# Memory attentions: squares added over feature tiles on VectorE before the all-ones products on TensorE

## What was changed

VectorE adds the squares of `h` and of the memory, eight tiles, down to two tiles in three additions of 128x512 each, and the squares of the keys, eight tiles, down to four in one addition of 128x1024. TensorE multiplies two tiles by the ones instead of eight for the memory and for `h`, and four instead of eight for the keys. It now waits for VectorE (`squares_added`) in place of ScalarE's squares. VectorE does the memory's additions ahead of the split of the last chunk of the projection before, those of `h` at the start of the norm, and that of the keys after four of the five splits that follow the norm. The diff also takes out helpers that nothing calls.

```diff
+        def pe_norm_added(pe, at):
+
+            pe.wait_ge(squares_added, at.value("added", 1))
+            for k in range(2):
+                last = mm(ps[:, 4, 0:S], cst("ones"), mix[:, k, :], start=k == 0, stop=k == 1)
+            last.then_inc(summed, 1)
+            for k in (("added", "norm", "normed") if "normed" in at.n else ("added", "norm")):
+                at.add(k)
...
         def pe_memory(pe, at, l):
             n = 4 * l
 
             def memory_sums():
-                for k in range(KT):
-                    if k % 2 == 0:
-                        pe.wait_ge(mem_squared, n + k // 2 + 1)
-                    last = mm(ps[:, 7, 0:S], cst("ones"), mem_sq[:, k, :], start=k == 0, stop=k == KT - 1)
+                pe.wait_ge(squares_added, at.value("added", 1))
+                at.add("added")
+                for k in range(2):
+                    last = mm(ps[:, 7, 0:S], cst("ones"), mem_sq[:, k, :], start=k == 0, stop=k == 1)
                 last.then_inc(memory_sums_done, 1)
...
                 if c == 0:
-                    pe_norm(pe, at)
+                    pe_norm_added(pe, at)
...
                 if c == 0:
+                    pe.wait_ge(squares_added, at.value("added", 1))
+                    at.add("added")
                     for hd in range(4):
-                        pe.wait_ge(k_squared, n + hd + 1)
-                        for k in range(2):
-                            last = mm(banks(4, 2)[:, hd * S:(hd + 1) * S], cst("ones"), k_sq[:, 2 * hd + k, :],
-                                      start=k == 0, stop=k == 1)
+                        last = mm(banks(4, 2)[:, hd * S:(hd + 1) * S], cst("ones"), k_sq[:, 2 * hd, :],
+                                  start=True, stop=True)
                     last.then_inc(memory_sums_done, 1)
...
-        def dve_norm(dve, at, gain, ahead=True, split=True):
+        def dve_norm(dve, at, gain, ahead=True, split=True, added=False):
 
             n = at.n["norm"]
+            if added:
+                for c in range(1, 4):
+                    add_squares(dve, at, c)
+                dve.drain().then_inc(squares_added, 1)
...
+        def add_squares(dve, at, c):
+
+            dve.wait_ge(squared, 4 * at.n["norm"] + c + 1)
+            tt(dve, mix[:, 0:2, :], mix[:, 0:2, :], mix[:, 2 * c:2 * c + 2, :], ADD)
...
             for c in range(ahead, 2):
                 split_lo(dve, at)
+            for c in range(1, 4):
+                dve.wait_ge(mem_squared, n + c + 1)
+                tt(dve, mem_sq[:, 0:2, :], mem_sq[:, 0:2, :], mem_sq[:, 2 * c:2 * c + 2, :], ADD)
+            dve.drain().then_inc(squares_added, 1)
             split_lo(dve, at)
             residual(dve, at, 0, 0 if l else 4)
...
-            dve_norm(dve, at, lambda t: sm("g_xattn", KT * l + t, KT * l + t + 1))
-            for c in range(5):
+            dve_norm(dve, at, lambda t: sm("g_xattn", KT * l + t, KT * l + t + 1), added=True)
+            for c in range(4):
                 split_lo(dve, at)
+            dve.wait_ge(k_squared, n + 4)
+            by_head = k_sq.rearrange("p (hd k) n -> p hd k n", k=2)
+            tt(dve, by_head[:, :, 0, :], by_head[:, :, 0, :], by_head[:, :, 1, :], ADD)
+            dve.drain().then_inc(squares_added, 1)
+            split_lo(dve, at)
             dve.wait_ge(memory_roots, 3 * l + 2)
```

More of the change, by code:

```diff
@@ L245, in __init__ @@
         self.n = {"meet": 0, "chunk": 0, "evac": 0, "act": 0, "silu": 0, "conv": 0,
-                  "fetch": 0, "half": 0, "norm": 0, "x": 0, "down": 0}
+                  "fetch": 0, "half": 0, "norm": 0, "x": 0, "down": 0, "added": 0}
         self.split_chunks = []
@@ L346, in tiles @@
             return ap.rearrange("p (t n) -> p t n", n=n)
-        def flat(t):
-            return t[:, :, :].rearrange("p a b -> p (a b)")
         def banks(b, n=1):
@@ L541, in build @@
         evacuated = sem("evacuated")
-        met = sem("met")
         silu_done = sem("silu_done")
+        squares_added = sem("squares_added")
         conv_done = sem("conv_done")
@@ L876, in x_ready @@
             return ready
[L878 to L890, removed]
         def pe_ff(pe, at):
@@ L932, in pe_ff @@
             at.add("evac", 4)
[L934 to L952, removed]
         def pe_memory(pe, at, l):
@@ L1783, in copy @@
             return nc.scalar.activation(o, i, ACT.Copy, **kw)
[L1785 to L1803, removed]
         def split_hi_half(act, at, half):
@@ L1839, in split_lo @@
             split_lo_half(dve, at, 1)
[L1841 to L1870, removed]
         def act_root(act, o, i, scale, eps):
@@ L1912, in act_norm @@
             at.add("norm")
[L1914 to L1932, removed]
-            act.drain().then_inc(met, 1)
-            act.wait_ge(met, at.step("scores"))
-            act.drain().then_inc(met, 1)
-            act.wait_ge(met, at.step("scores less their maxima"))
-            activate(ae, ae, ACT.Exp, scale=scale)
-            act.drain().then_inc(met, 1)
-            act.wait_ge(met, at.step("exponentials"))
-            act.drain().then_inc(met, 1)
-            act.wait_ge(met, at.step("probabilities"))
-            act.drain().then_inc(met, 1)
-            act.wait_ge(met, at.step("transposes"))
-            n = 2 * units * P
-            copy(slot(12, 2)[:, 0:n], banks(4, 4)[:, 0:n])
-            act.drain().then_inc(met, 1)
-            act.wait_ge(met, at.step("transposes copied out"))
         def act_memory(act, at, l, ahead):
@@ L2584, in build @@
         MUL, ADD, SUB = ALU.mult, ALU.add, ALU.subtract
-        def split_x(dve):
-            nc.vector.tensor_copy(x_hi[:, :, :], mix[:, :, :])
-            dve.drain()
-            nc.vector.tensor_tensor(x_lo[:, :, :], mix[:, :, :], x_hi[:, :, :], SUB)
-        def dve_norm(dve, at, gain, ahead=True, split=True):
+        def dve_norm(dve, at, gain, ahead=True, split=True, added=False):
             n = at.n["norm"]
+            if added:
+                for c in range(1, 4):
+                    add_squares(dve, at, c)
+                dve.drain().then_inc(squares_added, 1)
             def low(c):
@@ L2613, in dve_norm @@
             at.add("norm")
-        def dve_head_norm(dve, at, src, dst, gain, groups, sq=mix, before=None, after=None):
-            x = dst is None
-            dst = mix if x else dst
-            nc.vector.tensor_tensor(sq[:, 0:groups, :], src[:, 0:groups, :], src[:, 0:groups, :], MUL)
[L2621 to L2626, removed]
-            dve.drain().then_inc(met, 1)
-            dve.wait_ge(met, at.step("sums of squares"))
-            if x:
-                split_lo(dve, at)
-            dve.drain().then_inc(met, 1)
-            dve.wait_ge(met, at.step("roots"))
-            for g in range(groups):
-                nc.vector.scalar_tensor_tensor(dst[:, g, :], src[:, g, :], gain(g), rstd[:, g * S:(g + 1) * S],
-                                               MUL, MUL)
-            if x:
-                dve.drain()
-                split_x(dve)
-            if after:
-                after()
-            dve.drain().then_inc(met, 1)
-            dve.wait_ge(met, at.step("normed"))
+        def add_squares(dve, at, c):
+            dve.wait_ge(squared, 4 * at.n["norm"] + c + 1)
+            tt(dve, mix[:, 0:2, :], mix[:, 0:2, :], mix[:, 2 * c:2 * c + 2, :], ADD)
         def residual(dve, at, c, bank=0):
@@ L2650, in residual @@
             at.add("evac")
-        def dve_softmax(dve, at, biased=None, lam=None):
-            dve.drain().then_inc(met, 1)
-            dve.wait_ge(met, at.step("scores"))
-            if biased:
-                biased()
-            scores = ae if biased else tiles(banks(0, 4))
-            top, total = tiny[:, 16:24], tiny[:, 24:32]
-            nc.vector.reduce_max(top, scores, AX)
-            dve.drain()
-            tt(dve, ae, scores, scalars(top, [P, 8, S]), SUB)
-            dve.drain().then_inc(met, 1)
-            dve.wait_ge(met, at.step("scores less their maxima"))
-            dve.drain().then_inc(met, 1)
-            dve.wait_ge(met, at.step("exponentials"))
-            nc.vector.reduce_sum(total, ae, AX)
-            dve.drain()
-            nc.vector.reciprocal(total, total)
-            dve.drain()
-            if lam is not None:
-                second = total.rearrange("p (a c b) -> p a c b", c=2, b=2)[:, :, 1, :]
-                ts(dve, second, second, lam)
-            tt(dve, ae, ae, scalars(total, [P, 8, S]), MUL)
-            if lam is not None:
-                e4 = slot(10, 2).rearrange("p (a c n) -> p a c n", a=2, c=2)
-                tt(dve, e4[:, :, 0, :], e4[:, :, 0, :], e4[:, :, 1, :], ADD)
-            dve.drain().then_inc(met, 1)
-            dve.wait_ge(met, at.step("probabilities"))
-            dve.drain().then_inc(met, 1)
-            dve.wait_ge(met, at.step("transposes"))
-            dve.drain().then_inc(met, 1)
-            dve.wait_ge(met, at.step("transposes copied out"))
         def dve_memory(dve, at, l, ahead, more):
```

## The program it belongs to

```python
def memory_cross_attention(h, mem_n, w_q, w_kv, q_gain, k_gain, w_o):
    q = rms_norm((h @ w_q).reshape(b, t, MEM_HEADS, MEM_HEAD_DIM), q_gain)
    k, v = jnp.split(mem_n @ w_kv, 2, axis=-1)
    k = rms_norm(k.reshape(b, m, MEM_HEADS, MEM_HEAD_DIM), k_gain)
    ...
    p = jax.nn.softmax(jnp.einsum('bthd,bmhd->bhtm', q, k) * MEM_HEAD_DIM ** -0.5, axis=-1)
    ...
# in first_block, in each layer:
y_mem = memory_cross_attention(rms_norm(h, norm_xattn[l]), rms_norm(mem, norm_mem[l]), ...)
```

## Where the time went without the edit

| | |
|---|---|
| median of 3 runs | 2932.06 us (2930.52 to 2936.13) |
| profiled execution | 2928.37 us, span 2926.6 us |
| TensorE matmul busy | 2790.3 us (95%) |
| VectorE busy | 2134.8 us (73%) |
| ScalarE busy | 1702.4 us (58%) |
| chain that ended last | PE 65%, DVE 12%, DMA 11%, ACT 6%, issue 4% |

### One profiled run, no edit

One profiled execution on the slowest core, in us unless ns is written; L12 is line 12 of the kernel. 1 busy time (PEld: TensorE's weight loads), 2 busy tenths in 40 slices (PEclk: granted clock), 3 DMA queues, 4 the chain that ended last, 5 costly groups with the idle time before them and its releaser, 6 DMA issues.

```text
span 2926.6 us, 44110 instructions
## 1 busy us (share of the span) xinstructions
PE 2790.3 (95%) x18634; PEld 2483.8 (85%) x18634; DVE 2134.8 (73%) x2081; ACT 1702.4 (58%) x1775; POOL 116.3 (4%) x112
## 2 busy tenths in 40 slices
PE   6778999998899999999999999999999999999999
PEld 5667999998798888888888888888888799989999
DVE  7884445556446888888888888888888666766676
ACT  5314444357545677776767777676777564445543
POOL 7340000000000000000000000000000000000000
PEclk9889999999899999999999999999999999999999
DMA  5103335553335999999999999999999644534453
GB/s 198 58 2 102 130 130 187 179 167 104 109 121 196 349 354 351 346 357 348 348 346 344 350 349 347 353 346 343 352 352 365 221 133 165 181 130 145 159 187 130
DMA packets 238004, 690.42 MB, mean 236 GB/s; under 512 B 10609, under 2 KB 169457, under 8 KB 178417
## 3 DMA queue, kind: packets, MB, share of 16 engines
q1 hardware_dynamic: 235728, 685.52, 65.0%
q10 hardware_dynamic: 2080, 2.10, 0.2%
HBM read 686.53 MB, written 1.05 MB: 235 GB/s over the span
## 4 chain that ended last, share of the span: by engine, by line
PE 65%; DVE 12%; DMA 11%; ACT 6%; issue 4%; DVEq 1%; POOL 0%; POOLq 0%; ACTq 0%; SPq 0%
PE ps L800 18%; PE ps L802 18%; PE ps L801 18%; DMA ring<-moe 10%; DVE more_lo L3478 3%; DVE w_lo L3478 2%; PE ps L860 1%; PE ps L1647 1%; ACT more_hi L1783 1%; DVE w_lo L1831 1%; ACT arena L1780 1%; DMA more_raw<-moe 1%; DVE mix L2604 1%; ACT w_hi L1815 1%; PE ps L1088 1%
## 5 line engine op out<-in xcount | busy, mean ns | idle before, releaser
L1831 DVE TENSOR_TENSOR w_lo<-ring,w_hi 128x1024 fp32r<-128x1024 f32 x362 | 448.7, 1253 | 346.8 <-ACT w_hi L1815 345.7
L1815 ACT ACTIVATE w_hi<-ring 128x1024 fp32r<-128x1024 f32 x362 | 381.0, 1058 | 421.1 <-PE ps L802 403.2
L800 PE MATMUL ps<-x_hi,w_hi 128*128 128x256 f32 x1952 | 559.6, 287 | 19.2 <-DVE w_lo L1831 8.5
L801 PE MATMUL ps<-x_lo,w_hi 128*128 128x256 f32 x1952 | 553.9, 284 | 0.0
L802 PE MATMUL ps<-x_hi,w_lo 128*128 128x256 f32 x1952 | 553.7, 284 | 0.0
L1783 ACT ACTIVATE w_hi<-ring 128x2048 fp32r<-128x2048 f32 x232 | 445.3, 1920 | 168.2 <-DMA ring<-moe 146.5
L3478 DVE TENSOR_TENSOR w_lo<-ring,w_hi 128x2048 fp32r<-128x2048 f32 x232 | 523.6, 2286 | 21.8 <-ACT w_hi L1783 21.3
L800 PEld LDWEIGHTS ps<-x_hi,w_hi 128*128 128x128 f32 x1952 | 375.7, 192 | 27.8 <-issue 20.0
L801 PEld LDWEIGHTS ps<-x_lo,w_hi 128*128 128x128 f32 x1952 | 375.9, 193 | 0.3
L802 PEld LDWEIGHTS ps<-x_hi,w_lo 128*128 128x128 f32 x1952 | 375.9, 193 | 0.0
L1783 ACT ACTIVATE more_hi<-ring 128x2048 fp32r<-128x2048 f32 x115 | 220.7, 1919 | 132.7 <-DMA ring<-moe 125.0
(11 more groups left out here) (391 smaller groups left out, 5055.0 us busy)
## 6 DMA issues: line engine op xcount, KB each, us to landing
ring<-moe SPq DMA_DIRECT2D x347, 1024.0 KB, 6.7
more_raw<-moe SPq DMA_DIRECT2D x115, 1024.0 KB, 6.9
ring<-ffn_w_up SPq DMA_DIRECT2D x44, 1024.0 KB, 5.1
ring<-ffn_w_down SPq DMA_DIRECT2D x22, 1024.0 KB, 4.8
ring<-xa_w_kv SPq DMA_DIRECT2D x16, 1024.0 KB, 5.4
ring<-w_in SPq DMA_DIRECT2D x16, 1024.0 KB, 6.5
ring<-da_w_qkv SPq DMA_DIRECT2D x12, 1024.0 KB, 5.1
ring<-ff_w_gate SPq DMA_DIRECT2D x11, 1024.0 KB, 5.3
```

Of the source, the lines that this page charges most:

```text
L800: mm(o, lhs[0], rhs[0], start=start, stop=False)
L801: mm(o, lhs[0], rhs[1], start=False, stop=False)
L1815: nc.scalar.activation(w_hi[:, half_slot(at, half), :], ring[:, s_, half * 1024:half * 1024 + 1024], ACT.Copy).then_inc(hi_ready, 1)
L1831: nc.vector.tensor_tensor(w_lo[:, i, :], ring[:, s_, half * 1024:half * 1024 + 1024], w_hi[:, i, :], ALU.subtract).then_inc(lo_ready, 1)
```

## Measured

New time over old: 0.9936, so faster.

The changed kernel took 2909.45 us (median of 4 runs, 2907.63 to 2912.68) beside 2931.29 us for the kernel before: 21.8 us less, ratio 0.9936 with a 95% interval of 0.9923 to 0.995.

A forecast was written before the change was run, and what follows sets the result against it. TensorE was taken to bound the kernel where the change acts; removed records save 6.9 us per layer, 13.8 us for two, so 2932.1 - 13.8 = 2918.3 us. Predicted 2918.5 us, range 2913.5 to 2925.

The forecast's parts named there:

- the sum of the prediction: Six sums over two layers: 6.9 us per layer from fewer records, 2932.1 - 13.8 = 2918.3 us.
- the whole of it lies on the path: TensorE, 262 to 345 us: shorter sums move its work and the chain behind forward, 13.8 us for two layers.
- the additions are free: VectorE's additions, about 0.69 or 1.23 us each, fit its idle time; no new TensorE wait, nothing added to the path.
- the 1.5 us forecast: Memory's sum: VectorE's additions should end about 1.5 us ahead of TensorE's start of it.
- the term of the clock: After each layer's two waits, TensorE slow for 48 products more would give back about 17 us, ending at 2936 us.

The follow-up runs named there:

- the repeated profiles: Second profiles of the unedited kernel before (2927.13 us, ratio 0.9999) and of the unedited changed kernel (2915.35 us, ratio 0.996 to the kernel before).

## Looking back

### Why the sum of the prediction held and its time missed

**The main cause: 64 fp32 matmul records fewer on TensorE (a fp32 product leaves two), in six sums that lie on the path of TensorE and of the chain behind it: 13.9 us.** The forecast took 0.216 us for a record, 2.6 us for each sum of the memory and of h, 1.7 us for each sum of the keys, 13.8 us in all. With the products put back and all else of the change kept, the gain was gone (ratio to the kernel before 1.0014, interval 1.0004 to 1.0024). Profiles of that kernel and of the changed one at the same granted clock of TensorE (0.95 and 0.94 of full speed in the two attentions) differ by 13.9 us in the attentions. Taking length times (1 - clock) off, as an estimate of what the half clock (1.2 instead of 2.4 GHz) cost, leaves 270.7 to 271.0 us for the two attentions in the three profiles with the 64 records, the kernel before twice and the one with the products put back, and 257.2 to 257.6 us in the three of the changed kernel. With 256 records more than the changed kernel, the kernel took 48.5 us longer; priced at 0.216 us they make 55.

The Trainium skill, page "FP8 and Floating Point Precision", section "TensorE Precision Notes", says that a true fp32 product takes four passes through the array. The trace roughly agrees: a fp32 product of 256 columns took two records at 0.216 us, 0.43 us, 3.6 times the 0.12 us after which a product of rounded halves followed the last one.

**That the whole of it lies on the path, as the forecast had it, held.** TensorE had two waits in the first layer's attention, 4.4 and 2.9 us, and has the same two after, as both the work ahead of them and the chains that end them moved forward together. The root of the memory's sum came 2.59 us earlier.

**That the additions are free held as far as the attentions show it.** VectorE did them in 2.2 us, 2.2 us and 1.2 us, but for 0.4 us in time in which it had been idle, and they ended 1.2 to 2.2 us before TensorE wanted them. The smallest margin was a little less than the 1.5 us forecast. No wait of TensorE for them appears, and with the products put back the attentions, less the half clock, were no longer than in the kernel before (270.7 against 270.8 and 271.0 us). Why that kernel as a whole came out 0.04 to 0.24% slower than the kernel before isn't shown.

**What failed is the term of the clock, which the sum set to zero.** The forecast took the 13.8 us off the first median of the kernel before, 2932.1 us, as if the clock and the executions stayed the same. It spoke of the half clock only as a way to lose time, and its range (2913.5 to 2925 us) left little room below. The first comparison gave 2909.45 against 2931.29 us, 21.8 us. In its two profiles, whose spans differ by 20.8 us, the attentions became 18.8 us shorter, but there the half clock cost about 15.8 us before and 10.7 us after, so 5 of the 7 us above the forecast are that. 3.3 us of them lie in the queries' sums and the scores behind them, which have the same instructions in both kernels: 10.17 us before (granted clock 0.66), 6.84 us after (1.00). In the repeated profiles they took 8.51 us before and 8.52 us after. The other 2 us lie outside the attentions and were not traced to single places.

**The extra belongs to executions, not to the change.** The kernel before, run again, had the attentions 3.2 us shorter than in its first profile. In the two later comparisons its median was 2927.81 and 2928.71 us, some 3 us under the first one, and the changed kernel's was 2915.35 and 2916.19 us, some 6 us above the first one. The ratios there are 0.996 (0.9946 to 0.9974), about 12 us, and 0.9953 (0.9938 to 0.9968), 13.8 us of 2929; both intervals leave out the 0.9926 of the first medians, though they overlap that of the first ratio (0.9936, 0.9923 to 0.995). Nor do the runs bear out that shorter sums shorten the slow clock: with 256 records more, the half clock cost about 8 us in the two attentions, not more than the 10.7 to 15.0 us in the changed kernel. The Trainium skill, page "TensorE: Matmul & The Clock Gate", section "What you observe", says that the moment at which the clock rises differs from run to run. The repeated profiles fit that: the second attention of the changed kernel took 133.80, 136.66 and 136.54 us at granted clocks of 0.96, 0.94 and 0.94.

**What stays open.** Why the four first executions of the changed kernel lay lower than most later ones (2907.6 to 2912.7 us, against 2911.5 to 2915.5 and 2909.8 to 2921.2 us) isn't shown. Their granted clock was 0.980 to 0.982, that of the next five 0.978 to 0.979, that of the last six 0.977 to 0.982. The later comparisons ran on two different chips, and the chip of the first isn't on record. The profiles name where the slow clock fell, not what decided it.

### What to carry to other kernels

A reduction over tiles that TensorE does by fp32 products with an all-ones matrix costs it 0.43 us per tile of 256 columns; adding the tiles on VectorE first costs it about 0.74 us per two tiles, and added nothing to the attentions here, as VectorE was idle ahead of those sums. Ask whether the engine behind the sum waits too: here 13.8 us off the sums were 13.9 us off the attentions. When a gain is half a per cent, compare stages at equal granted clock and repeat the comparison before giving its surplus a cause.

### What the runs showed of the hardware that was not expected

Executions of one program differ by more than the first three times of the kernel before suggested (2930.5 to 2936.1 us): 44 later ones took 2920.5 to 2943.9 us. In five profiles of the kernels before and after, the mean granted clock lay between 0.979 and 0.982; a thousandth of the span is 2.9 us. And the experts' stage, between two table loads of ScalarE with the same instructions in each kernel and no part in the change, took from 1378.1 to 1386.6 us in them, with the DMA engines at 93 to 94%. The slow stretch in the queries' sums came back in place but not in length, and was missing in one profile: their 48 records took 10.17 and 8.51 us in the kernel before, and 6.84, 8.52 and 8.52 us in the changed one.
